# Two changes to the order of work in a hybrid decoder layer: the recurrence's operand work, and the sample rows' convolution

## The diff under test

In the recurrence, `qkT` (q k product times decay) leaves `lower` and is done after the last merge; SiLU of group 1 is done before the sixth `masked`, that of group 2 (v) after the first `masked` of the next step; ScalarE instead of GpSimd scales v and k beta (`vb`, `kbg`); GpSimd's gate of z goes behind the operands and the first level. The decode's `sample_norm` moves from the last step to step 4, its stores and those of the gates move with it. For the sample rows the four taps are computed in the tile layout (`sample_taps`, once, in step 6) and put over eight columns of the ninth tile; its q, k, v rows are stored from there, and the sample stage loads them and loses its own convolution, SiLU and norm. Its loads now begin with these rows and the states.

```diff
 def gdn_pool operands(t):
-            pool.wait_ge(kb_ready, t + 1)
-            pool.tensor_tensor(vb[:, par], qkv[:, par, 2, :].rearrange("p (h j) -> p h j", h=H), per_head(beta_v, t), ALU.mult).then_inc(vb_ready, 1)
-            pool.tensor_tensor(kbg[:, par], kb[:], columns(eg), ALU.mult).then_inc(kbg_ready, 1)
...
-            if there(t):
-                gate_z(t)
             if there(t + 1):
                 operands(t + 1)
                 first_level(t + 1)
+            if there(t):
+                gate_z(t)
...
 def gdn_act(act):
+        def value_operands(t):
+            act.wait_ge(qkv_ready, 3 * (t + 1))
+            if t >= 2:
+                act.wait_ge(s_ps, t - 1)
+            for h in range(H):
+                last = act.activation(vb[:, t % 2, h, :], qkv[:, t % 2, 2, h * P:(h + 1) * P], ACT.Copy, scale=beta_v[:, t, h:h + 1])
+            last.then_inc(vb_ready, 1)
+            act.wait_ge(kb_ready, t + 1)
+            ch.sync()
+            for h in range(H):
+                last = act.activation(kbg[:, t % 2, h, :], kb[:, h, :], ACT.Copy, scale=eg[:, h:h + 1])
+            last.then_inc(kbg_ready, 1)
...
                 tanh_conv(t + 2, 1)
+            if prep:
+                value_operands(t + 1)
+            if conv:
                 square_qk(t + 2)
                 tanh_conv(t + 2, 2)
...
 def gdn_dve(dve):
+        def sample_taps():
+            now = cs[:, LAST % 2, :, EDGE + r0:EDGE + r0 + BS]
+            dve.wait_ge(cs_loaded[LAST % 2], 16 * (LAST // 2 + 1))
+            ch.done(v.tensor_tensor(sc[:], now, bc(w_conv[:, :, EDGE:CONV_W], P, NB, BS), ALU.mult))
+            ch.link(v.tensor_tensor(hist[:].rearrange("p n b i -> p n i b"), hist[:].rearrange("p n b i -> p n i b"),
+                                    bc(w_conv[:, :, 0:EDGE].rearrange("p n (i o) -> p n i o", o=1), P, NB, EDGE, BS), ALU.mult))
+            for i in range(2):
+                ch.link(v.tensor_tensor(sc[:], sc[:], hist[:, :, :, i], ALU.add))
...
                 masked(t, 1)
+            if prep:
+                silu(t + 1, 2)
             if norms:
                 norm_begun(t + 1)
+            if t + 2 == LAST:
+                sample_taps()
...
                 lower(t + 1)
+            if conv:
+                silu(t + 2, 1)
             if n >= 6:
                 masked(t, 6)
...
                 merged(t, 6)
-            if conv:
-                silu(t + 2, 1)
+            if prep:
+                decayed_qk(t + 1)
             if out:
                 out_scaled(t - 1)
-            if conv:
-                silu(t + 2, 2)
...
-            if t == TILES:
+            if t == OD_AT:
                 sample_norm()
...
 def phase_sample_gdn (sync)
+                sp.dma_start(rows[:], A["rows_s"].rearrange("a b (h j) -> (b h) a j", h=H)).then_inc(rows_in, 16)
+                sp.dma_start(state[:], A["state_gdn"].rearrange("i k v -> k i v")).then_inc(s_loaded, 16)
-                for dst, src in [(taps[:, 0:CONV_W - 1, :], A["state_conv"]),
-                                 (taps[:, CONV_W - 1, :], A["proj"][row0:row0 + BS, 0:CONV_CH]),
-                                 (w_conv[:].rearrange("p i c -> p (i c)"), A["w_conv"].rearrange("i c -> (i c)").partition_broadcast(BS)),
-                                 (gate[:], A["gates_s"][0].rearrange("b (h o) -> (b h) o", o=1)),
+                for dst, src in [(gate[:], A["gates_s"][0].rearrange("b (h o) -> (b h) o", o=1)),
...
 def phase_sample_gdn (vector)
-                ch.link(v.tensor_tensor(taps[:], taps[:], w_conv[:], ALU.mult))
-                ch.link(v.tensor_tensor(taps[:, 0:2, :], taps[:, 0:2, :], taps[:, 2:4, :], ALU.add))
-                v.tensor_tensor(taps[:, 0, :], taps[:, 0, :], taps[:, 1, :], ALU.add).then_inc(conv_ready, 1)
...
-                v.tensor_tensor(qk_rows, qk_rows, bc(rn[:].rearrange("p (h o) -> p h o", o=1), BS, 2 * H, DK), ALU.mult).then_inc(qkv_ready, 1)
```

More of the change, by code:

```diff
@@ L156 @@
           "gd_vb": 22080, "gd_kbg": 23104, "gd_kw": 24128, "gd_dtu": 25152, "gd_osq": 25664,
-          "gd_cv": 26176, "gd_w_conv": 27712, "gd_egrow": 32320, "gd_kT": 33856, "gd_qT": 34368, "gd_kbT": 34880, "gd_cs": 35392, "gd_TT": 41536, "gd_full": 42560,
+          "gd_cv": 26176, "gd_w_conv": 27712, "gd_hist": 27760, "gd_sc": 28048, "gd_egrow": 32320, "gd_kT": 33856, "gd_qT": 34368, "gd_kbT": 34880, "gd_cs": 35392, "gd_TT": 41536, "gd_full": 42560,
           "gd_LT": 43584, "gd_prod": 44608, "gd_nwT": 45120, "gd_qgT": 45632, "gd_qkT": 46656, "gd_u": 47680, "gd_low": 48192, "gd_on": 48704,
@@ L640, in recurrence @@
     w_conv = at("w_conv", [P, NB, CONV_W])
+    hist, sc = at("hist", [P, NB, BS, EDGE]), at("sc", [P, NB, BS])
     w_gn = at("w_gn", [P, DV])
@@ L686, in recurrence @@
     HB = NB // 3
+    OD_AT = 4
+    r0 = LP - LAST * P
     O_PS, S_PS = W_PS, U_PS
@@ L717, in gdn_sp @@
         sp.dma_start(w_conv[:], A["w_conv_t"]).then_inc(w_loaded, 16)
+        sp.dma_start(hist[:], A["state_conv_t"]).then_inc(w_loaded, 16)
         def load_cs(t):
@@ L751, in gdn_sp @@
                 sp.dma_start(w_sub[:], A["w_subln"].partition_broadcast(BS * H)).then_inc(od_loaded, 16)
-        sp.wait_ge(od_ready, 1)
-        for b in range(BS):
-            sp.dma_start(A["mix"][LP + b, HW:2 * HW].rearrange("(h j) -> h j", h=H), od[b * H:(b + 1) * H, :]).then_inc(out_done, 16)
+                sp.dma_start(A["gates_s"][0], gu[r0:r0 + BS, LAST, :]).then_inc(out_done, 16)
+                sp.dma_start(A["gates_s"][1], bu[r0:r0 + BS, LAST, :]).then_inc(out_done, 16)
+            if t == OD_AT + 1:
+                sp.wait_ge(od_ready, 1)
+                for b in range(BS):
+                    sp.dma_start(A["mix"][LP + b, HW:2 * HW].rearrange("(h j) -> h j", h=H), od[b * H:(b + 1) * H, :]).then_inc(out_done, 16)
+            if t == LAST:
+                sp.wait_ge(qkv_ready, 3 * TILES)
+                sp.wait_ge(qk_ready, 2 * H * TILES)
+                sp.dma_start(A["rows_s"].rearrange("a b c -> b a c"), qkv[r0:r0 + BS, LAST % 2, :, :]).then_inc(out_done, 16)
         sp.wait_ge(s_ready, 4 * TILES)
         sp.dma_start(A["p_gdn"].rearrange("h k v -> k h v"), S[:]).then_inc(out_done, 16)
[L757 to L761, removed]
+        sp.wait_ge(out_done, 16 * (4 + BS))
         sp.wait_ge(on_stored, 16 * TILES)
@@ L928, in first_tap @@
                 if t == 0:
-                    act.wait_ge(w_loaded, 16)
+                    act.wait_ge(w_loaded, 32)
                     act.wait_ge(edge_ready, 1)
@@ L1023, in tap @@
                 last = v.scalar_tensor_tensor(cv[:, b, :], cs[:, t % 2, b, i:i + P], w_conv[:, b, i:i + 1], cv[:, b, :], ALU.mult, ALU.add)
-            if i == CONV_W - 1:
+            if i < CONV_W - 1 or t == LAST:
+                ch.done(last)
+            else:
                 last.then_inc(conv_ready, 1)
-            else:
-                ch.done(last)
+            if i == CONV_W - 1 and t == LAST:
+                part = slice(g * HB, (g + 1) * HB)
+                ch.sync()
+                v.tensor_tensor(cv[:, part, r0:r0 + BS], sc[:, part, :], hist[:, part, :, 2], ALU.add).then_inc(conv_ready, 1)
+        def sample_taps():
[6 more added lines that the diff above has]
+                ch.link(v.tensor_tensor(sc[:], sc[:], hist[:, :, :, i], ALU.add))
         def silu(t, g):
@@ L1068, in lower, with decayed_qk @@
             v.tensor_tensor(LT[:, t % 2], bank(KK_PS), dt[:], ALU.mult).then_inc(lt_ready, 1)
+        def decayed_qk(t):
             dve.wait_ge(dtu_ready, t + 1)
@@ L1414, in phase_sample_gdn @@
         state = sb("state", [P, N, DV])
-        taps, w_conv = sb("taps", [BS, CONV_W, CONV_CH]), sb("w_conv", [BS, CONV_W, CONV_CH])
-        th, qkv, sq = sb("th", [BS, CONV_CH]), sb("qkv", [BS, 3, H * DK]), sb("sq", [BS, 8, DK])
-        ss, rn, rt = sb("ss", [BS, 8]), sb("rn", [BS, 8]), sb("rt", [BS, 8])
         z, zt, zg, w_gn = sb("z", [N, DV]), sb("zt", [N, DV]), sb("zg", [N, DV]), sb("w_gn", [N, DV])
@@ L1426, in phase_sample_gdn @@
         s1, r1, r2 = sb("s1", [N, 1]), sb("r1", [N, 1]), sb("r2", [N, 1])
-        loaded, rows_out, rows_in = sem("loaded"), sem("rows_out"), sem("rows_in")
-        steps, conv_ready, th_ready, qkv_ready = sem("steps"), sem("conv_ready"), sem("th_ready"), sem("qkv_ready")
+        loaded, rows_in, steps = sem("loaded"), sem("rows_in"), sem("steps")
         eg_ready, zt_ready, diag_ready = sem("eg_ready"), sem("zt_ready"), sem("diag_ready")
@@ L1437, in phase_sample_gdn @@
         s_loaded, o_ready, stored = sem("s_loaded"), sem("o_ready"), sem("stored")
-        LOADS = 7 + BS
+        LOADS = 4 + BS
         row0 = CONV_W - 1 + LP
@@ L1443, in _ @@
             def _(sp):
-                n = 0
-                for dst, src in [(taps[:, 0:CONV_W - 1, :], A["state_conv"]),
-                                 (taps[:, CONV_W - 1, :], A["proj"][row0:row0 + BS, 0:CONV_CH]),
```

(16 more changed lines are left out.)

## The computation

```python
ext = jnp.concatenate([conv_prev.astype(xc.dtype), xc], axis=1)
conv = jax.nn.silu(sum(ext[:, i:i + t] * w_conv[i] for i in range(CONV_W)))
q, k, v = jnp.split(conv, [GDN_QK_W, 2 * GDN_QK_W], axis=-1)
q = l2norm(q.reshape(bsz, t, GDN_HEADS, GDN_DK)) * (GDN_DK ** -0.5)
k = l2norm(k.reshape(bsz, t, GDN_HEADS, GDN_DK))
...
kk = jnp.einsum('bihd,bjhd->bhij', ki, ki)
A = eye + jnp.where(strict, kk * decay * bh[..., :, None], 0.0)
vb = jnp.swapaxes(vi * bi[..., None], 1, 2)
kb = jnp.swapaxes(ki * (bi * jnp.exp(G))[..., None], 1, 2)
sol = lax.linalg.triangular_solve(A, jnp.concatenate([vb, kb], axis=-1),
                                  left_side=True, lower=True, unit_diagonal=True)
u = sol[..., :GDN_DV] - jnp.einsum('bhik,bhkv->bhiv', sol[..., GDN_DV:], S)
qk = jnp.einsum('bihd,bjhd->bhij', qi, ki) * decay
o = (jnp.einsum('bihd,bhdv->bhiv', qi * jnp.exp(G)[..., None], S)
     + jnp.einsum('bhij,bhjv->bhiv', qk, u))
```

## Where the time went without the edit

| | us |
|---|---|
| median of three runs (2127.76 to 2129.39) | 2128.44 |
| the profiled execution | 2128.49 |
| its span | 2126.7 |
| VectorE busy | 1277.5 (60%) |
| GpSimd busy | 685.5 (32%) |
| ScalarE busy | 440.6 (21%) |
| VectorE starts its gates for the recurrence | 781.13 |
| first load of the sample stage is issued | 1174.34 |
| first TensorE work of the attention stage | 1256.00 |

### One profiled run, no edit

The page is one execution under the profiler, slowest core; times in us unless marked ns, Lnnn a source line. Parts: engine busy times, 40 slices in busy tenths (PEclk is TensorE's granted clock), DMA queues, the critical chain, the costliest instruction groups (busy, mean ns, idle before and its releaser), DMA issues. The chain is left out here.

```text
span 2126.7 us, 23555 instructions
## 1 busy us (share of the span) xinstructions
PE 1631.9 (77%) x8809; PEld 818.7 (38%) x8809; DVE 1277.5 (60%) x2217; ACT 440.6 (21%) x1178; POOL 685.5 (32%) x571
## 2 busy tenths in 40 slices
PE   3699978897989955767675167888984499999980
PEld 2344334232323302656565134445542233333330
DVE  3999889888888854767764553566755111111117
ACT  2200000000000014545452012333330011111111
POOL 1146546554555632242431000000001243434413
PEclk9799965998989956888887567999996699999995
DMA  8688999999999994011100642010000899999857
GB/s 299 212 292 307 417 418 411 421 421 421 419 422 422 421 402 178 22 48 32 31 17 21 194 164 101 35 42 33 25 35 33 359 354 397 409 422 393 320 155 276
DMA packets 132104, 521.04 MB, mean 245 GB/s; under 512 B 27500, under 2 KB 49324, under 8 KB 88191
## 3 DMA queue, kind: packets, MB, share of 16 engines
q0 software_dynamic: 63792, 416.02, 48.6%
q1 hardware_dynamic: 67942, 103.46, 14.2%
q10 hardware_dynamic: 256, 0.07, 0.0%
HBM read 551.46 MB, written 52.89 MB: 284 GB/s over the span
## 5 line engine op out<-in xcount | busy, mean ns | idle before, releaser
L477 DVE TENSOR_TENSOR ram<-ram 128x2048 f32<-128x2048 f32 x128 | 293.1, 2290 | 74.9 <-DMA ram<-in_cache_k,pd_pages 71.5
L574 PE MATMUL ps<-ram 128*128 128x512 f32 (+1 forms) x768 | 311.3, 559 | 0.0
L484 DVE TENSOR_REDUCE ram<-ram 128x32 f32<-128x2048 f32 x128 | 291.5, 2278 | 0.0
L340 POOL DMA_INDIRECT ram<-in_cache_k,pd_pages x128 | 166.5, 1301 | 306.9 <-DVE ram L484 282.2
L347 POOL DMA_INDIRECT ram<-in_cache_v,pd_pages x128 | 209.8, 1639 | 102.9 <-PE ps L586 47.6
L586 PE MATMUL ps<-ram 128*32 128x512 f32 x1024 | 168.7, 751 | 95.6 <-DMA ram<-in_cache_v,pd_pages 88.4
L574 PEld LDWEIGHTS ps<-ram 128*128 128x128 f32 x768 | 149.0, 217 | 174.9 <-issue 174.9
L572 PE MATMUL ps<-ram 128*128 128x512 f32 x384 | 178.7, 620 | 0.0
L1725 POOL DMA_DIRECT2D scr_hn<-am_hn x9 | 6.1, 676 | 473.7 <-DVE am_hn L1856 473.7
L2329 PE MATMUL ps<-arena,ex_xT 128*64 128x512 f32 x704 | 155.9, 596 | 0.0
L399 ACT ACTIVATE ram<-ps 128x512 f32<-128x512 f32 (+1 forms) x75 | 41.0, 546 | 548.1 <-PE ps L574 332.7
(11 more groups left out here) (396 smaller groups left out, 2453.9 us busy)
## 6 DMA issues: line engine op xcount, KB each, us to landing
scr_ys<-ex_y SPq DMA_DIRECT2D x64, 256.0 KB, 7.2
ram<-in_w_in SPq DMA_DIRECT2D x7, 2048.0 KB, 20.7
scr_proj<-ram SPq DMA_DIRECT2D x39, 256.0 KB, 7.0
scr_projT<-ram SPq DMA_DIRECT2D x27, 256.0 KB, 8.3
ram<-scr_projT SPq DMA_DIRECT2D x8, 786.0 KB, 5.1
ram<-in_x SPq DMA_DIRECT2D x9, 512.0 KB, 4.3
x<-scr_proj SPq DMA_DIRECT2D x1, 4608.0 KB
am_x<-in_x SPq DMA_DIRECT2D x9, 512.0 KB, 3.6
```

The costliest lines, as they stand in the source:

```text
L340: pool.indirect_dma_start(out=keys[:, j % RING].rearrange("p a c -> p (a c)"), out_offset=None, in_=A["cache_k"].rearrange("g (l a) c -> ( ...
L477: v.tensor_tensor(keys[:, j % RING], keys[:, j % RING], bc(q[:, b:b + 1, :], P, CHUNK, HW), ALU.mult).then_inc(k_mult, 1)
L484: v.tensor_reduce(s[:, b % 2, CHUNK * i:CHUNK * (i + 1), :], keys[:, j % RING].rearrange("p a (c j) -> p a c j", j=DQ), AX_X, ALU.add).the ...
L574: last = pe.matmul(ps[:, 4 + u % 4, 0:wd], xT[:, t, c * P:(c + 1) * P], w_in[:, n % NW, c, 0:wd], start=(c == 0), stop=(c == KD - 1))
```

## Measured

Faster: a run takes 2.2% less time than it did.

The changed kernel takes 2080.01 us, the median of four runs (2077.63 to 2081.64); before, on the same chip, 2128.91 us (2127.76 to 2129.64). The ratio is 0.9778, 95% interval 0.976 to 0.9797: 48.9 us less, inside the range of the prediction, 8 us above its middle.

What follows compares the result with a forecast made beforehand. VectorE's order of work was taken to set the pace in the recurrence and sample stage; savings of 36 + 3.5 + 17 = 56 us gave 2072 us, range 2054 to 2090 us.

Steps and rivals of the forecast that it cites:

- 36 us in the recurrence: VectorE's waits for decay factor and tanh, 18.9 and 17.4 us from 880 us on, go; 40 us counted, less 4.
- 3.5 us at its tail: At the recurrence's end, eight stores of 2.7 us leave the tail; with the gates' stores 3.5 us.
- 17 us in the sample stage: Convolution and norm leave the chain; u begins some 37 us after the stage's first load instead of 54.
- ScalarE's eight new scalings: In the recurrence, ScalarE's added scalings, 2.4 us per step, were to fit into its idle time.
- waits that return at TensorE: In the recurrence, waits returning at TensorE's products, together with the sample taps, were to take back 4 us.
- the attention norm's move from the tail into a step: The decode's norm was only to move from the tail into a recurrence step; no cost was counted.
- The other side: Scalings and late z gate join the chain between tiles; nine steps grow some 5 us each: 2153 us; slower 0.03.

## Review

### Why the prediction was right, and its gain 8 us too large

The prediction had three terms: 36 us in the recurrence, 3.5 us at its tail and 17 us in the sample stage, 56 us in sum; 48.9 us came by the medians, 50.1 us in the two traces up to the attention stage.

**The main cause: in the recurrence VectorE no longer waits for GpSimd's decay factor and ScalarE's tanh.** Before, each step of about 36 us held two VectorE waits, some 3.2 us for a decay factor that GpSimd made only after gating z, and 2.4 us for a tanh that stood behind ScalarE's squares. In the profile of the changed kernel neither is left, and the same product and SiLU start without a wait; and with the recurrence's part of the change alone the kernel took 2093.06 us, ratio 0.9817 (0.9787 to 0.9847): about 35 of the 49 us. With GpSimd's old order and the old place of the q k product put back, 19.2 us of the first wait returned and the recurrence grew by 17.2 us; with the two SiLUs put back, 13.2 us of the second returned, and it grew by 6.3 us. No run put both back at once; together they return 23.5 of the 30.0 us by which the recurrence got shorter in the trace. Another 0.6 us a step came from where the prediction had not looked: VectorE's sum of the first level took 1.15 us beside a GpSimd product of 128x512, which now runs earlier, and takes 0.54 us. That ScalarE's eight new scalings would fit into its idle time also held: ScalarE's busy time rose by 20.6 us, from 440.6 to 461.2, and the steps got shorter.

**The step that failed: the size of the recurrence's term.** The prediction took all waits, 40 us, and gave 4 us back for the sample taps and for waits that return at TensorE. In the trace the recurrence is 30.0 us shorter, not 36: with the recurrence's part alone 35.6 us, where 40 were counted, and the sample rows' part takes 5.5 us of it back. The two causes:

- A step lost 5.1 us on average (35.8 to 30.7 us with the recurrence's part alone, from one step's subtraction of decays to the next, over seven steps), and not the 6.1 us that both waits (5.5) and the first level (0.6) had taken. Two limits meet there. GpSimd's z gate (three products of 128x512), moved behind the operands, now runs beside VectorE's norm, two of whose instructions of 0.17 us then take up to 1.24 us, 2 us in a step. And VectorE's first merge comes behind TensorE's w product (2.05 us at a granted clock of 0.50), which before the change began during the wait for the tanh; without that wait VectorE would reach the first merge sooner than TensorE. With the z gate's products left out the norm was fast again, but the wait for the merge grew to 1.73 us and the recurrence lost only 2.7 us; with the w product cut to a quarter it lost nothing; with both it lost 5.6 us. That the waits would return at TensorE did not hold as such: for its two products of each merge VectorE waited 29.8 us (880 to 1120 us), against 35.8 us before (880 to 1150 us).
- The sample rows' part (the taps and the attention norm, now inside the recurrence) costs 5.5 us there (354.2 against 348.6 us). The prediction had counted the attention norm's move from the tail into a step as free: it takes 6.7 us there (1004.27 to 1011.00 us) and took 3.9 us in the tail (1159.12 to 1163.06), as three of its four products, which take some 0.28 us in the tail, take 1.07 to 1.30 us beside GpSimd's z gate. The sample taps, which were counted, take some 2 us of VectorE's time. But the traces also differ where the norm does not run and the taps take at most 0.2 us: two such steps are 0.7 and 0.9 us longer than with the recurrence's part alone, and in these two the w product ran at a granted clock of 0.50 (2.07 and 2.05 us) instead of 1.00 (1.16 and 1.13 us). Whether the sample rows' part caused that is not shown.

**The sample stage was sized right.** The prediction had the output row begin 37 us after the stage's first load instead of 54, because the rotation would wait for the attention rows' load. It was 36.9 instead of 53.9 us, and VectorE waited 14.09 us for that load; the state products, done at 1171.1 us, no longer kept VectorE waiting. With the recurrence's part alone, where the stage is unchanged, it stayed at 54.0 us. The tail gave 2.8 us of the 3.5.

**The other side did not come.** It had the new scalings and the late z gate lengthen each step by 5 us. The late z gate did reach VectorE, but not through a semaphore: it held single instructions, for about 2 us in a regular step, most of which TensorE's first merge would have taken anyway.

### What to carry to other kernels

When an engine that sets the pace has waits in each step, move what it asks for later and what the others owe it earlier, but look at what the other engines did during the wait: here TensorE's w product had begun under it, and came out behind it. Read the second engine's queue through the same stretch before taking the whole wait as gain. Work that is moved "off the path" onto GpSimd's free time still has a price where VectorE runs chains of tiny instructions on SBUF; here it had none beside VectorE's products that read PSUM. And before a wait in a trace of a cut kernel is put down to the order of work, look at TensorE's granted clock in that stretch: a low stretch that has moved makes waits of its own.

### What was not expected of the hardware

VectorE instructions on 12 columns that read only SBUF took 1.12 to 1.24 us instead of 0.17 us when a GpSimd product of 128x512 was running, and ended 0.02 to 0.04 us after it; an instruction of 0.17 us that began in the gap between two products was not held (L105 at 944.00 us), nor were the products of VectorE that read PSUM beside GpSimd (0.69 us before and after). With the z products left out all of them took 0.17 us. It was there before the change too: the first level's sum of 128x256, both inputs in SBUF, took 1.15 us (951.47 to 952.62 us) while a GpSimd product of 128x512 ran until 952.34 us. The Trainium skill, page "SBUF — State Buffer", section "Who interferes with whom", states that a VectorE instruction with two SBUF inputs contends with a GpSimd instruction that reads SBUF, and that VectorE in a 2-port mode contends with GpSimd, where the first to issue holds the shared ports for its whole instruction and the other is blocked. The trace agrees: L104 began 0.07 us after its GpSimd product and ended 0.04 us after that one's end, so what a held instruction loses is the rest of the GpSimd instruction, however short it is itself. In which mode the instructions with one SBUF input ran (L104, L106) the trace does not show.

A TensorE product may also cost twice as much without any change of its own: the w product's 2.05 us fell into a stretch (941.8 to 944.0 us) with a granted clock of 0.50, the lower of TensorE's two levels, and so it was before the change (955.9 to 958.1 us, 0.50). In the one step of the changed kernel in which it ran at 1.00 (1004.5 to 1005.6 us), it took 1.13 us. The low stretch of the first case lasted from 938.4 to 944.9 us; in the 3 us ahead of it TensorE had been idle for 0.52 and 0.83 us.
